# Four modulation pieces moved from the first projection's chunk 1 into the first attention

**Trace summary.** How to read it: one execution, slowest core, us unless ns; L and a number is a source line. 1 busy time by engine, 2 the same in 40 slices (tenths; PEclk the granted TensorE clock), 3 DMA queues, 4 the chain that set the end, 5 groups by cost and what they waited for, 6 DMA issues and landing times.

```text
span 1211.4 us, 16719 instructions
## 1 busy us (share of the span) xinstructions
PE 1124.6 (93%) x5877; PEld 897.1 (74%) x5877; DVE 727.2 (60%) x1320; ACT 602.3 (50%) x1180; POOL 255.9 (21%) x324
## 2 busy tenths in 40 slices
PE   5989999999889989999998999999799999999997
PEld 1667677767668777787776887888588888888785
DVE  3487877777663764743346586563665646455543
ACT  3345454444762546644555544454444455445552
POOL 1582522081005150321202030000122202011100
PEclk8999999998999999999899999999899999999999
DMA  8756454325013232232104756555366664444301
GB/s 331 163 174 199 125 161 126 106 87 157 19 53 102 77 104 88 70 90 68 70 2 158 279 161 204 155 171 180 101 208 178 192 186 127 122 138 123 105 1 52
DMA packets 79290, 157.94 MB, mean 130 GB/s; under 512 B 5792, under 2 KB 6088, under 8 KB 78952
## 3 DMA queue, kind: packets, MB, share of 16 engines
q1 hardware_dynamic: 75880, 147.41, 39.2%
q0 software_dynamic: 3328, 9.46, 3.3%
HBM read 153.73 MB, written 3.11 MB: 129 GB/s over the span
## 4 chain that ended last, share of the span: by engine, by line
PE 76%; DVE 9%; ACT 6%; issue 4%; POOL 3%; DMA 2%; SPq 0%; ACTq 0%; POOLq 0%; DVEq 0%
PE bank L771 18%; PE bank L773 17%; PE bank L772 17%; PE bank L920 5%; PE bank L895 4%; PE bank L905 3%; PE bank L996 3%; PE bank L969 2%; DVE w_lo L1727 2%; POOL small L1536 2%; PE bank L981 2%; PE bank L791 2%; DVE work L1747 1%; ACT w_hi L1123 1%; DMA work<-in_w_ada_dram 1%
## 5 line engine op out<-in xcount | busy, mean ns | idle before, releaser
L771 PE MATMUL bank<-w_lo,h_hi 128*128 128x512 f32 (+1 forms) x1152 | 457.8, 397 | 22.8 <-DVE h_lo L1796 7.2
L773 PE MATMUL bank<-w_hi,h_hi 128*128 128x512 f32 (+1 forms) x1152 | 443.4, 385 | 0.0
L772 PE MATMUL bank<-w_hi,h_lo 128*128 128x512 f32 (+1 forms) x1152 | 443.1, 385 | 0.0
L1727 DVE TENSOR_TENSOR w_lo<-raw,w_hi 128x1024 fp32r<-128x1024 f32 x224 | 287.6, 1291 | 169.5 <-ACT w_hi L1123 168.3
L1123 ACT ACTIVATE w_hi<-raw 128x1024 fp32r<-128x1024 f32 x224 | 235.9, 1057 | 267.2 <-PE bank L773 215.3
L771 PEld LDWEIGHTS bank<-w_lo,h_hi 128*128 128x128 f32 x1152 | 219.8, 191 | 72.1 <-issue 24.0
L773 PEld LDWEIGHTS bank<-w_hi,h_hi 128*128 128x128 f32 x1152 | 219.2, 190 | 44.2
L772 PEld LDWEIGHTS bank<-w_hi,h_lo 128*128 128x128 f32 x1152 | 220.1, 191 | 38.6
L920 PE MATMUL bank<-work,stage 128*128 128x128 f32 x640 | 92.6, 286 | 0.0
L1715 POOL TENSOR_TENSOR stage<-stage 128x512 f32<-128x512 f32 x24 | 41.4, 1743 | 219.1 <-DVE stage L551 219.1
L920 PEld LDWEIGHTS bank<-work,stage 128*128 128x128 f32 x640 | 83.4, 200 | 1.2 <-issue 0.4
(11 more groups left out here) (175 smaller groups left out, 1125.4 us busy)
## 6 DMA issues: line engine op xcount, KB each, us to landing
raw<-in_b_w_in_dram SPq DMA_DIRECT2D x80, 512.0 KB, 3.7
raw<-in_w_in_dram SPq DMA_DIRECT2D x56, 512.0 KB, 4.2
raw<-in_a_w_in_dram SPq DMA_DIRECT2D x48, 512.0 KB, 4.1
raw<-in_w_ada_dram SPq DMA_DIRECT2D x32, 512.0 KB, 3.8
work<-in_w_ada_dram SPq DMA_DIRECT2D x16, 512.0 KB, 11.5
raw<-in_w_out_dram SPq DMA_DIRECT2D x16, 512.0 KB, 3.5
raw<-in_a_w_out_dram SPq DMA_DIRECT2D x16, 512.0 KB, 4.1
raw<-in_b_w_out_dram SPq DMA_DIRECT2D x8, 512.0 KB, 3.5
```

What stands on the lines that cost most here:

```text
L771: pe.matmul(bank, hT(h_hi, ph, at, tt), w_lo[:, s, k, lo:lo + w], start=first, stop=False)
L772: pe.matmul(bank, hT(h_lo, ph, at, tt), w_hi[:, s, k, lo:lo + w], start=False, stop=False)
L773: mm = pe.matmul(bank, hT(h_hi, ph, at, tt), w_hi[:, s, k, lo:lo + w], start=False, stop=last)
L1727: dve.tensor_tensor(w_lo[:, i % SPLIT, :, :], raw[:, PIECE_AT[p] % RAW, :, :], w_hi[:, i % SPLIT, :, :].bitcast(F32), ALU.subtract).then_i ...
```

**Old kernel.**

| | before |
|---|---|
| median of the runs | 1212.48 us |
| the profiled execution's own time | 1213.09 us |
| span of the profiled execution | 1211.4 us |
| TensorE matmul busy | 1124.6 us (93%) |
| VectorE busy | 727.2 us (60%) |
| ScalarE busy | 602.3 us (50%) |
| GpSimd busy | 255.9 us (21%) |
| mean granted TensorE clock | 0.973 |

**Task.**

```python
for l in range(DEPTH):                         # DEPTH = 2
    sh, sc, gt = jnp.split(jax.nn.silu(c) @ w_ada[l] + b_ada[l], 3, axis=-1)
    sh_c, sc_c, gt_c = jnp.split(jax.nn.silu(c_ctx) @ w_ada[l] + b_ada[l], 3, axis=-1)
    h = rms_norm(x, norm_g[l]) * (1 + sc[:, None]) + sh[:, None]
    hc = rms_norm(ctx, norm_g[l]) * (1 + sc_c) + sh_c
    ... = split_proj(h @ w_in[l])              # the projection "in0" for l = 0
    ... = split_proj(hc @ w_in[l])
    # three kinds of attention (A, B, C) on x and ctx, then @ w_out[l], gated by gt, gt_c
x = second_block(x, ...)
```

**Change tried.** Of the 24 modulation pieces beside the first projection, those beside chunk 1 are taken away. The order of the pieces is kept for chunks 4 and 5 of layer 0 and chunks 0 to 2 of layer 1, which now stand beside chunks 2 to 6. Chunk 3 of layer 1 follows after chunks 4 and 5 of layer 1, in the attention alone; its products stand in steps 29 to 32 after the projection's count of steps has begun, and its column total in step 34 (15 steps after the first one alone).

```diff
-ADA_BESIDE = dict(zip(pieces_of("in0")[4:], ada_pieces(0, (4, 5)) + ada_pieces(1, range(4))))
-
-ADA_READY = {p: was[:2] for p, was in zip(pieces_of("in0")[5:], ADA_BESIDE.values()) if was[2] == 3}
+ADA_NOT_BESIDE = [("in0", 1, pair) for pair in range(4)]
+
+ADA_BESIDE = dict(zip([p for p in pieces_of("in0")[4:] if p not in ADA_NOT_BESIDE], ada_pieces(0, (4, 5)) + ada_pieces(1, range(3))))
+
+ADA_READY = {p: ADA_BESIDE[was][:2] for was, p in zip(pieces_of("in0"), pieces_of("in0")[1:]) if was in ADA_BESIDE and ADA_BESIDE[was][2] == 3}
...
     for n, p in enumerate(pieces_of("in0")[SPLIT:], SPLIT):
-        order += [ahead[n + SPLIT], ADA_BESIDE[p]]
+        order += [ahead[n + SPLIT], ADA_BESIDE.get(p)]
...
-PIECES = (first_pieces() + ada_pieces(1, (4, 5)) + pieces_of("out0") + pieces_of("in1")
+PIECES = (first_pieces() + ada_pieces(1, (4, 5, 3)) + pieces_of("out0") + pieces_of("in1")
...
-        tasks = {first + i + i // 4: [("products", p)] for i, p in enumerate(ada_pieces(1, (4, 5)))}
-        for i, j in ((0, 3), (5, 4), (10, 5)):
+        tasks = {first + i + i // 4: [("products", p)] for i, p in enumerate(ada_pieces(1, (4, 5, 3)))}
+        for i, j in ((0, 2), (5, 4), (10, 5), (15, 3)):
             tasks.setdefault(first + i, []).append(("ada", "ada1", j))
...
-                    before = {("ada0", 4): None, ("ada0", 5): ("ada0", 4, 1), ("ada1", 0): ("ada0", 5, 1), ("ada1", 5): ("ada1", 4, 0)}.get((name, j), (name, j - 1))
+                    before = {("ada0", 4): None, ("ada0", 5): ("ada0", 4, 1), ("ada1", 0): ("ada0", 5, 1), ("ada1", 4): ("ada1", 2), ("ada1", 5): ("ada1", 4, 0),
+                              ("ada1", 3): ("ada1", 5, 0)}.get((name, j), (name, j - 1))
```

**Estimate beforehand.** The prediction took TensorE to bound the kernel, so waits cost only where its queue stops. It summed 1212.5 - 4.5 + 8.9 + 1 to about 1217.5 us, range 1211 to 1223.

**Outcome.** Run time went up by 0.53%.

| | before | after |
|---|---|---|
| median of the runs | 1212.83 us | 1217.56 us |
| ratio after to before | | 1.0053, 95% interval 1.0035 to 1.0072 |
| the profiled execution's own time | 1213.09 us | 1216.91 us |
| span of the profiled execution | 1211.4 us | 1215.2 us |
| TensorE matmul busy | 1124.6 us | 1122.4 us |

Two of the six runs of the kernel before were disturbed (1299.49 and 6210.64 us) and stay out of the ratio; the median of the other four is 1212.24 us. The kernel became slower by half a per cent, at the time forecast. The two traces show that this small number is the difference of two larger ones. In chunk 1 the stop at the second head turn is nearly gone. The first four rows come from the timelines of PE, DVE, ACT and POOL of the kernel after (start, us, instruction, and in brackets the idle time before and what ended it); the lines have moved by two to three.

What follows compares the result with a forecast made beforehand.

Steps and rivals of the forecast that it cites:

- -4.5 us in chunk 1: Chunk 1 of the first projection: earlier second head turn, 1.7 to 2.7 us, plus held clock, 2.4 us; together about 4.5 us less.
- +8.9 us in the four steps: Attention alone: four whole pieces stretch four steps from 1.1 to about 3.3 us each, 8.9 us more.
- +1 us of slow clock: Attention alone: TensorE idles two thirds of the four steps, and a lower clock behind them may cost about 1 us.
- the way to a faster kernel: Chunk 1 stop and slow clock vanish, 6 us; chunks 2 and 3 wait less; a third of products hides: about 1209 us.
- mechanism: Chunk 1, second head turn, 3.78 us late: ScalarE copy behind a split awaiting a weight load, held until VectorE's products free the slot.
- a stop of about 2 us stays: Chunk 1: the heads' chain through GpSimd and VectorE stays, so the turn starts near 87 to 87.8 instead of 89.59.
- with a stop of only about 2 us I expect the clock to hold: Chunk 1, behind the second head turn: full clock gives back some twelve products at 0.2 us each, 2.4 us.
- The column totals only move by one place: Whole kernel: one column total fewer in the projection, one more in the attention; no time entered in the sum.

**Why the sum was right, and which of its terms were not.**

**The main cause.** The kernel is slower because four pieces of VectorE products and the column total behind them (the matmuls with ones that sum the products over the partitions), placed in the attention alone, cost 14.2 us there (9.16 us ahead at the first of those steps, 5.06 us behind after the total, by the same events in both traces), while taking the pieces from chunk 1 shortened the projection by 9.3 us only. Another 1.3 us came back later and 0.1 us was lost between. The spans differ by 3.8 us, the runs by a ratio of 1.0053 (1.0035 to 1.0072).

**The forecast** was 1217.5 us, and 1217.56 was measured, but that the two agree so closely is luck. The forecast was made of -4.5 us in chunk 1, +8.9 us in the four steps and +1 us of slow clock, which add up to 1217.9 us and not to 1217.5. The gain in chunk 1 was taken 1.4 us too small and that of chunks 2 to 6, 3.0 us, was left out; the cost behind the four steps was taken 5.2 us too small and that of the steps 0.9 us too large. These errors nearly cancelled. Of the way to a faster kernel that was named beside it, one half came true, as the stop nearly vanished with its slow clock and the later chunks gained too; the other did not, as the products did not hide in gaps.

**Chunk 1, mechanism right, size too small.** The prediction said that the second head turn of chunk 1 (TensorE's transposition of the second tile's heads) waits behind a ScalarE queue that waits for a weight load, which VectorE's products hold up. With the pieces gone the stop fell from 3.78 to 0.44 us and the clock stayed full. With chunk 5 free of pieces instead of chunk 1 the stop (4.0 us) and the half clock came back and the time rose to 1222.45 us, so it is this stop that the change removed, not the number of pieces beside the projection. With the products of chunk 1 shortened to 16 columns but their pieces still loaded, the stop fell to 2.3 us only: most of it is the raw slot (the SBUF buffer of a loaded piece) that VectorE frees late. What failed was the step that a stop of about 2 us stays, as the chain of the heads ends at 87 to 87.8: that chain itself became faster and ended at 85.84. GpSimd's two rotary multiplies for the second tile took 1.89 us instead of the 3.40 us of the kernel before; with the shortened products they took 2.40 us. Beside the multiplies of 3.40 us lay 1.7 us of VectorE's products and remainders, which read two tiles each, beside those of 2.40 us 0.65 us, and beside those of 1.89 us 0.09 us. The Trainium skill, GPSIMD Engine Reference, section 8 "Key points", says that GpSimd shares its SBUF interfaces with VectorE and contends with instructions that read two SBUF inputs; the traces agree, as the multiplies took longer the more of these instructions lay beside them, but no run isolated this. Chunk 1 gave 5.85 us instead of 4.5. The step "with a stop of only about 2 us I expect the clock to hold" was not put to the test by the change, as no such stop was left; with the shortened products a stop of 2.3 us was followed by half clock (granted 0.50 and 0.72 in the windows from 90 to 94 us), which speaks against it.

**Chunks 2 to 6, held for no change, gave 3.0 us.** "The column totals only move by one place" was counted as zero. In chunk 2 TensorE's queue holds one total less, and the lead of the kernel after grows there by 1.7 us, from 6.2 to 7.9 us; with chunk 5 freed instead, one total is gone in that chunk and it gave 1.7 us. The other 1.3 us are a balance of stretches at half clock. The kernel after lost 1.6 us in one behind a total that ends at 126 us (0.63 in the window from 130 to 134 us), and the kernel before 1.6 us in one behind a total that ends at 173 us (0.62 from 174 to 178 us). Near 206 to 218 us both have one, and the kernel before lost 1.3 us more: its granted clock was 0.72, 0.50 and 0.93 in three windows of 4 us, that of the kernel after 0.90, 0.67 and 1.00 in the same stretch of work. From the first head turn of chunk 1 to the last of the projection the kernel after took 174.0 us and two further kernels with the same projection 173.8 and 174.0 us, the kernel before 182.9 us, so these gains repeat; why the clock falls at one total and not at another was not isolated.

**The four product steps, right.** 8.9 us were forecast from 3.3 us a step against 1.1 us; 8.0 us were lost: the first step took 2.7 us and the others 3.24 us each.

**The total behind them, the term that failed.** The prediction gave 1 us to a slow clock there and nothing to the total; 6.2 us were lost. TensorE had worked about a third of the product steps, and the clock fell from 1.00 to 0.50 about when its last stop there began (0.80 in the window from 299 to 301 us). The stop took 4.64 us, and the 16 matmuls of the total took 3.54 us instead of the 1.84 us that the projection paid; the clock was full again only some 9 us after they had begun. With the total moved eight steps on, to where the clock was full, its step lost 2.0 us and the four steps from its old place on lost 1.4 us. With the total left in its place and only the products ahead of it shortened to 16 columns, its matmuls ran at full clock (1.92 us) and its step lost 2.6 us instead of 4.5. So the total costs 2.0 to 2.6 us by its place, and the rest of the 6.2 us goes with the half clock. The Trainium skill, TensorE: Matmul & The Clock Gate, section "What's actually happening", has a clock of two levels, set by how busy TensorE has been of late; the trace agrees, with a granted clock of 0.50 after the idle steps and 1.00 before them.

**What stays open.** The stretches at half clock behind stops do not come at the same places in two kernels. The kernel before has one at 334 to 337 us (granted 0.50) and the kernel after none in the same work, behind the same stop of 2.59 us, which returned 1.3 us that no part of the change explains. The rows of TensorE's timeline behind this stop, before and after:

```profile
334.53 1.09 PE L905 MATMUL bank<-ident,stage 128*128 128x128 f32 x4 [2.59 <-DVE h_lo L1824]
...
339.59 0.63 PE L907 MATMUL bank<-ident,stage 128*128 128x128 f32 x4 [2.59 <-DVE h_lo L1827]
```

This was not isolated. The ledger is also of one execution of each kernel; its 3.8 us lie just below the interval of the ratio, which on 1212.8 us is 4.2 to 8.7 us.

**What to carry to other kernels.**

Where a kernel moves work from one engine's busy stretch to another, price it at both ends by the queue it stands in: the piece taken out of chunk 1 was worth more than its own time, because it held a buffer that a load, a split and a copy waited for. A step that leaves TensorE idle can cost twice, once as idle time and once as the half clock of whatever TensorE does next. Here the total cost less where it did not stand right behind such steps: with it moved eight steps on, the attention lost 11.4 us instead of 14.2. A forecast whose total fits can have terms that do not, so compare the same events of both traces along the whole span before trusting its reasons.

**What the runs showed of the hardware that was not expected.**

The column total, 16 matmuls of one output column each in the trace, took 1.84 us at full clock and 3.54 us at half: it follows the granted clock almost fully, although so little streams through. The stop of 3.78 us in chunk 1 was followed by about 5.5 us at half clock and, with the products shortened, one of 2.34 us there by about 3 us, whereas stops of 1.4 us and 0.44 us there left it at 1.00. Behind a stop of 2.59 us at the same place of the code the clock was 0.50 in the kernel before and 1.00 in the kernel after; with the total moved eight steps on it was 1.00 at first and then 0.51 (window from 337 to 340 us). So in these traces the length of the stop alone does not tell whether the clock falls.
